# Gate rows of two mixers: a load from DRAM in place of products of ones with diagonals

### What is the reference?

```python
def trunk_layer(x, cond, mod_w, mod_b, norm_mix_g, norm_ffn_g, moe_params, mixer_fn):
    mod = (jax.nn.silu(cond) @ mod_w + mod_b).reshape(cond.shape[0], 6, D_MODEL)
    shift_m, scale_m, gate_m, shift_f, scale_f, gate_f = [mod[:, i, None, :] for i in range(6)]
    h = rmsnorm(x, norm_mix_g) * (1.0 + scale_m) + shift_m
    out, ctx_tensors = mixer_fn(h)
    x = x + gate_m * out
    h = rmsnorm(x, norm_ffn_g) * (1.0 + scale_f) + shift_f
    x = x + gate_f * hier_moe(h, *moe_params)
    return x, ctx_tensors
```

### Which lines change?

The gates of the two mixers no longer use diagonals. TensorE transposes the 16 gate columns of a layer (8 chunks, two token kinds) into 16 partitions of one bank, ScalarE copies them to a staging tile, stores them with two DMAs of 4 KB into a DRAM tensor, waits for both, and issues one load that reads the 8 KB for every partition (1 MB) into `gate_row`. The gates of the two mixtures of experts keep the diagonals.

```diff
+        gate_d = [nc.dram_tensor(f"gate_d{l}", [2, D], F32).ap() for l in range(2)]
...
+            def turn_gates(l):
+                pe.wait_ge(mod_ready, (3, 5)[l])
+                pe.transpose(PS[0:2 * KD, 3, 0:P], modc[:, l, 16:16 + KD, :].rearrange("p k c -> p (k c)"), ident
+                             ).then_inc(gate_turned, 1)
...
                 if n == 7:
                     pe.wait_ge(rest_loaded, 32)
-                    gate_rows(0, (3, 4, 3, 4), [0])
                 if n == 8:
-                    pe.wait_ge(gate_copied, 2)
-                    gate_rows(0, (3, 4, 3, 4), [1])
+                    turn_gates(0)
...
                 elif kind == "gate":
-                    gate_rows(2, [3, 4, 5, 6])
+                    turn_gates(1)
                 elif kind == "turn":
                     if a == 0:
-                        pe.wait_ge(gate_copied, 12)
+                        pe.wait_ge(gate_staged, 2)
...
+            def gate_to_memory(l):
+                act.wait_ge(gate_turned, l + 1)
+                act.activation(gate_stage[l], PS[0:2 * KD, 3, 0:P], ACT.Copy).then_inc(gate_staged, 1)
+                act.wait_ge(gate_staged, l + 1)
+                for c in range(2):
+                    act.dma_start(gate_d[l][c].rearrange("(k p) -> k p", p=P), gate_stage[l][c:2 * KD:2, :]).then_inc(gate_stored, 16)
+
+            def gate_from_memory(l):
+                act.wait_ge(gate_stored, 32 * l + 32)
+                act.dma_start(gate_row.rearrange("p a b -> p (a b)"),
+                              gate_d[l].rearrange("c d -> (c d)").unsqueeze(0).to_broadcast([P, 2 * D])).then_inc(gate_loaded, 16)
...
-                if n == 3 * TT - 1:
-                    gate_copies(0, (3, 4), range(2))
...
-            gate_copies(0, (3, 4), range(2, 4))
+            gate_to_memory(0)
+            gate_from_memory(0)
             for i in range(KH):
                 act.wait_ge(qk_copied, 3 * TT)
                 act.dma_start(new_v[i], vv[:, 0, i, :]).then_inc(kv_out, 16)
...
                 elif kind == "gate":
-                    gate_copies(2, [3, 4, 5, 6])
+                    gate_to_memory(1)
+                    gate_from_memory(1)
...
                 if n == 5:
                     mod_columns(0, 1, 2, 4, [])
-                    gate_diag(0)
...
-            dve.wait_ge(gate_copied, 4)
+            dve.wait_ge(gate_loaded, 16)
...
-            gate_diag(2)
...
                     if OUT_NO[ev] == 1:
-                        dve.wait_ge(gate_copied, 12)
+                        dve.wait_ge(gate_loaded, 32)
```

More of the change, by code:

```diff
@@ L362, in backbone_kernel @@
         oT = slot(5)[:, 0:QH * NT].rearrange("p (a b) -> p a b", a=QH)
-        diag_0 = slot(5)[:, 0:2 * D].rearrange("p (c k j) -> p c k j", c=2, k=KD)
         tm = tmp2.rearrange("p a b c -> p (a b c)")
@@ L391, in backbone_kernel @@
         smask_v = smask.rearrange("p a b c -> p (a b c)").rearrange("p (a b) -> p a b", a=TT)
-        diag_1 = sg1[1].rearrange("p a b c -> p (a b c)")[:, 0:2 * D].rearrange("p (c k j) -> p c k j", c=2, k=KD)
-        diags = [diag_0, diag_f, diag_1, diag_f]
         par_loaded, x_loaded, cache_loaded = sem("par_loaded"), [sem(f"x_loaded{t}") for t in range(TT)], sem("cache_loaded")
@@ L438, in backbone_kernel @@
         st_loaded = [sem("st_loaded0"), sem("st_loaded1")]
+        gate_turned, gate_staged, gate_stored, gate_loaded = map(sem, (
+            "gate_turned", "gate_staged", "gate_stored", "gate_loaded"))
+        gate_stage = [tm[0:2 * KD, 2048:2048 + P], cond.rearrange("p a b -> p (a b)")[0:2 * KD, 0:P]]
         y_ready, y_stored, fg_loaded = sem("y_ready"), sem("y_stored"), sem("fg_loaded")
@@ L643, in back_to_h, with gate_rows @@
                     mm.then_inc(hback_mm, 1)
-            def gate_rows(s, banks, chunks=range(2)):
+            def gate_rows(l, banks, chunks=range(2)):
                 for c in chunks:
-                    pe.wait_ge(diag_ready, 2 * s + c + 1)
+                    pe.wait_ge(diag_ready, 2 * l + c + 1)
                     for half in range(2):
                         pe.matmul(PS[:, banks[2 * c + half], :], ones,
-                                  diags[s][:, c, 4 * half:4 * half + 4, :].rearrange("p a b -> p (a b)"),
+                                  diag_f[:, c, 4 * half:4 * half + 4, :].rearrange("p a b -> p (a b)"),
                                   start=True, stop=True).then_inc(gate_mm, 1)
+            def turn_gates(l):
+                pe.wait_ge(mod_ready, (3, 5)[l])
+                pe.transpose(PS[0:2 * KD, 3, 0:P], modc[:, l, 16:16 + KD, :].rearrange("p k c -> p (k c)"), ident
+                             ).then_inc(gate_turned, 1)
             def project(lhs, rhs, out, ks=range(KD)):
@@ L721, in _ @@
             pe.wait_ge(glu_done, CB)
-            pe.wait_ge(gate_copied, 4)
             pe.wait_ge(qkT_copied, 3 * TT)
@@ L985, in pair @@
                     if p == 2:
-                        pe.wait_ge(gate_copied, 4 * s + 4)
+                        pe.wait_ge(gate_copied, 4 * l + 4)
                     mm, W = up(0, p, gate_half)
@@ L1006, in pair @@
                     if p == 1:
-                        gate_rows(s, (0, 1, 2, 3), [0])
+                        gate_rows(l, (0, 1, 2, 3), [0])
                         pe.wait_ge(gath_copied, 2 * g + 4)
-                        gate_rows(s, (0, 1, 2, 3), [1])
+                        gate_rows(l, (0, 1, 2, 3), [1])
                     pe.wait_ge(hidT_copied, g + 1)
@@ L1269, in first_evac, with gate_copies @@
                         a.then_inc(hT_act, 1)
[L1271 to L1275, removed]
+            def gate_copies(l, banks):
+                for i in range(4):
+                    act.wait_ge(gate_mm, 4 * l + i + 1)
+                    act.activation(gate_row[:, i // 2, (i % 2) * 512:(i % 2) * 512 + 512], PS[:, banks[i], :],
+                                   ACT.Copy).then_inc(gate_copied, 1)
+            def gate_to_memory(l):
[8 more added lines that the diff above has]
+                              gate_d[l].rearrange("c d -> (c d)").unsqueeze(0).to_broadcast([P, 2 * D])).then_inc(gate_loaded, 16)
             act.sem_inc(ov_stored, 16)
@@ L1459, in pair @@
                     if p == 1:
-                        gate_copies(s, (0, 1, 2, 3))
+                        gate_copies(l, (0, 1, 2, 3))
                     if p == PAIRS - 1:
@@ L1569, in _ @@
                     bank, part = UNTIL[ev] % 3, int(a[1])
-                    if a == "f1" and b == 0:
-                        act.wait_ge(gate_mm, 12)
                     if a[0] == "q":
@@ L1574, in _ @@
                         if part == 0:
-                            act.wait_ge(gate_copied, 8)
+                            act.wait_ge(gate_copied, 4)
                     dst = {"q": qtok, "k": ktok, "v": v1[part % 2]}.get(a[0])
@@ L1660, in experts @@
                 pool.wait_ge(h_stored, 16 * TT * (l + 1))
-                pool.wait_ge(gate_copied, 8 * l + 8)
+                pool.wait_ge(gate_copied, 4 * l + 4)
                 for p in range(BY_ROWS[l], PAIRS):
@@ L1795, in first_norm, with gate_diag @@
                             j.then_inc(hT_dve, 1)
[L1797 to L1801, removed]
+            def gate_diag(l):
+                for c in range(2):
+                    dve.tensor_tensor(diag_f[:, c, :, :], ident.unsqueeze(1).to_broadcast([P, KD, P]),
+                                      modc[:, l, 40:40 + KD, c].unsqueeze(2).to_broadcast([P, KD, P]),
                                       ALU.mult).then_inc(diag_ready, 1)
@@ L2093, in pair @@
                         dve.wait_ge(expert_free[0], 2 * base + 1)
-                        gate_diag(s)
+                        gate_diag(l)
                     dve.wait_ge(silu_done, g + 1)
@@ L2104, in gate_result @@
                         if p == DIRECT:
-                            dve.wait_ge(gate_copied, 4 * s + 4)
+                            dve.wait_ge(gate_copied, 4 * l + 4)
                             dve.wait_ge(pair_stored, 16 * DIRECT * (l + 1))
```

### Where does the old version spend its time?

One profiled execution on the slowest core, in us unless ns is written; L12 is line 12 of the kernel. 1 busy time (PEld: TensorE's weight loads), 2 busy tenths in 40 slices (PEclk: granted clock), 3 DMA queues, 4 the chain that ended last, 5 costly groups with the idle time before them and its releaser, 6 DMA issues. The chain is left out here.

```text
span 1327.9 us, 14437 instructions
## 1 busy us (share of the span) xinstructions
PE 1231.3 (93%) x5628; PEld 679.1 (51%) x5628; DVE 518.7 (39%) x1017; ACT 300.6 (23%) x715; POOL 134.3 (10%) x142
## 2 busy tenths in 40 slices
PE   4999989998999889989999999999999989999986
PEld 2543346445544333345767756776676455453332
DVE  1275666135100002645434646545565551000035
ACT  2122354123111111124122122311222241111112
POOL 0069900000000001001101000001000000000010
PEclk8999999999999999999999999999999999999999
DMA  9849997365999996632232322332234859999995
GB/s 380 347 174 367 371 420 291 129 259 216 403 426 426 424 427 276 295 128 79 72 120 72 143 80 82 124 129 78 79 143 169 345 198 400 428 426 425 426 423 227
DMA packets 35957, 346.11 MB, mean 261 GB/s; under 512 B 3985, under 2 KB 9361, under 8 KB 16529
## 3 DMA queue, kind: packets, MB, share of 16 engines
q1 hardware_dynamic: 23328, 315.37, 58.1%
q0 software_dynamic: 5040, 18.35, 3.5%
q10 hardware_dynamic: 7488, 11.01, 2.3%
HBM read 326.10 MB, written 18.61 MB: 260 GB/s over the span
## 5 line engine op out<-in xcount | busy, mean ns | idle before, releaser
L656 PE MATMUL PS<-ring,hT 128*128 128x512 f32 x432 | 190.8, 595 | 0.0
L872 PE MATMUL PS<-ring,hT 128*64 128x512 f32 x736 | 165.6, 593 | 11.8 <-issue 8.1
L656 PEld LDWEIGHTS PS<-ring,hT 128*128 128x128 f32 x432 | 81.4, 191 | 98.8 <-issue 98.0
L872 PEld LDWEIGHTS PS<-ring,hT 128*64 128x64 f32 x736 | 59.7, 137 | 113.4 <-issue 107.0
L1085 PE MATMUL PS<-ring 128*128 128x256 f32 x480 | 108.7, 379 | 1.2 <-ACT ring L1536 1.2
L892 PE MATMUL PS<-ring,area 128*64 128x512 f32 x400 | 91.5, 605 | 7.7 <-DMA ring<-moe_w_down 6.2
L1085 PEld LDWEIGHTS PS<-ring 128*128 128x128 f32 x480 | 91.1, 190 | 14.0 <-issue 1.6
L2097 DVE TENSOR_TENSOR area<-area,PS 128x512 f32<-128x512 f32 x16 | 11.0, 688 | 205.9 <-PE PS L872 205.9
L1066 PE MATMUL PS<-ring,area 128*128 128x512 f32 x192 | 83.8, 593 | 3.8 <-ACT area L1624 3.8
L1085 PE MATMUL PS<-ring,hT 128*128 128x256 f32 x360 | 82.6, 379 | 0.0
L872 PE MATMUL PS<-area,hT 128*64 128x512 f32 x272 | 68.1, 608 | 12.3 <-issue 10.8
(11 more groups left out here) (311 smaller groups left out, 1502.0 us busy)
## 6 DMA issues: line engine op xcount, KB each, us to landing
ring<-moe_w_down SPq DMA_DIRECT2D x25, 2048.0 KB, 19.4
ring<-mod_w SPq DMA_DIRECT2D x24, 2048.0 KB, 11.6
ring<-moe_w_up SPq DMA_DIRECT2D x24, 2048.0 KB, 14.5
ring<-moe_w_gate SPq DMA_DIRECT2D x22, 2048.0 KB, 13.9
ring<-in_w SPq DMA_DIRECT2D x20, 2048.0 KB, 7.6
area<-moe_w_up SPq DMA_DIRECT2D x8, 2048.0 KB, 15.0
area<-moe_w_gate SPq DMA_DIRECT2D x8, 2048.0 KB, 14.3
ring<-out_w SPq DMA_DIRECT2D x7, 2048.0 KB, 8.9
```

The source lines that it names most:

```text
L656: mm = pe.matmul(out, lhs(k), rhs(k), start=k == 0, stop=k == KD - 1)
L872: mm = pe.matmul(PS[64 * e:64 * e + 64, j, :], gT[:, 4 * half + k, 64 * e:64 * e + 64], w[e][k], start=half == 0 and k == 0, stop=half == ...
```

### How long did it take before?

| | before |
|---|---|
| median of 3 runs | 1328.21 us (1327.89 to 1332.15) |
| profiled execution: its time, its span | 1329.8 us, 1327.9 us |
| mean granted TensorE clock | 0.989 of full speed |
| TensorE busy, weight loads | 1231.3 us (93%), 679.1 us |
| VectorE, ScalarE, GpSimd busy | 518.7, 300.6, 134.3 us |
| read from and written to DRAM | 326.10 MB, 18.61 MB |

### What happened to the run time?

The kernel now needs 0.62% more time.

| | before | after |
|---|---|---|
| median (19 runs each) | 1327.65 us (1323.66 to 1332.15) | 1335.89 us (1332.74 to 1341.18) |
| ratio of the runs | | 1.0062, 95% interval 1.0053 to 1.0072 |
| profiled execution: time, span | 1329.8, 1327.9 us | 1337.87, 1336.1 us |
| mean granted TensorE clock of that execution | 0.989 | 0.976 |

What follows compares the result with a forecast made beforehand. Around both gates the program was taken to wait for engines, not weights. Layer 0's 2.4 us loss minus layer 1's 3.2 us gain made -0.8 us, so 1327.4 us, range 1322.5 to 1334.5.

Steps and rivals of the forecast that it cites:

- Attention opens: Layer 0: attention starts later by -1.8 - 1.9 + 0.6 + 1.5 + 4, about 2.4 us.
- Layer 1: Layer 1's gate: four products of 3.4 us become one 0.2 us transpose; 3.2 us gained, the wait hidden behind 7.03 us of projection.
- the queues quiet there: Layer 1's gate: DMA queues taken as quiet, where 128 KB on a quiet queue had taken 2.2 us.
- The small stores in layer 0: ScalarE ahead of attention: two stores and one load, about 1.5 us to issue, and an estimated 4 us until the stores land.
- The way to slower that was named: Small stores queue behind weight packets for 11.8 us, adding 7.8 us, giving 1335.2 us; chance of any slower result 0.25.
- What was taken as free: VectorE's diagonals were in its idle time; the two 1 MB loads have over 100 us until their use.

### Why was the prediction wrong?

Main cause of the outcome: in layer 0, ScalarE waits for its two small stores right where TensorE needs its copies of the transposed queries and keys. Attention opens 5.0 us late, where the prediction had 2.4 us, and after 9.93 us of idle TensorE runs some 24 us of attention's start at half clock (1.2 in place of 2.4 GHz), which costs another 6.2 us, for which the prediction had nothing. Layer 1 gives 3.3 us back: 5.0 + 6.2 - 3.3 = 7.9 us, against 8.2 us measured.

The two sums below count, in the profiled execution of each kernel, from the end of the eighth projection's modulation (153.72 us before, 150.64 us after) to ScalarE's first transposed copy, and to SyncE's first load of expert weights behind attention. The clock is the mean over all runs; the last column follows the ratio of the runs, with its 95% interval.

| kernel | to the first copy | to the expert load | mean clock | against before |
|---|---|---|---|---|
| before | 14.9 us | 67.8 us | 0.989 | |
| the change | 19.9 | 78.9 | 0.979 | +8.2 us (7.0 to 9.6) |
| change, load behind the copies | 14.0 | 72.0 | 0.979 | +2.4 (0.0 to 4.8) |
| change, ten useless products during the wait | 19.7 | 72.5 | 0.983 | +5.2 (3.1 to 7.3) |
| both of these (four products) | 13.8 | 68.2 | 0.985 | +1.1 (-0.9 to 2.9) |
| before, and ScalarE busy 3.94 us longer | 18.6 | 74.7 | 0.983 | +10.5 (7.8 to 13.3) |
| change, issues spread among the heads | 9.9 | 64.3 | 0.987 | -6.9 (-9.3 to -4.5) |

Point by point:

- **Layer 1: right.** The prediction put the gain at 3.2 us, since one transpose stands for products of 3.4 us and the projection behind it, 7.03 us, hides the wait. The trace shows 3.3 us; with the gate of layer 1 changed alone the kernel took 2.8 us less (0.5 to 5.0). It held by little. The prediction called the queues quiet there, and they were not: SyncE had issued a weight load 0.41 us ahead of the stores, the DMA engines were busy 82% of the time, and the stores took 6.93 us. TensorE went on 0.56 us before ScalarE was free.
- **The small stores in layer 0: mis-sized.** The prediction allowed about 1 us for the issues and 4 us for the landing. From the first issue to the load's issue the trace has 7.64 us: two issues of 1.22 and 0.62 us, then 5.8 us of wait, with the DMA engines 94% busy. So attention opens 5.0 us later than before from the same point, where 2.4 us were forecast. The Trainium skill, page "DMA: Bandwidth & Descriptors", section "Rules for kernel authors", advises to issue a DMA early and wait for it late; the trace agrees, with 7.64 us paid where the wait follows the issue at once, and none on this path where it follows 14 heads later.
- **The clock: the term that was missing.** The sum took every later stage as unchanged. But the start of attention is a chain of short steps between three engines, and at half clock each of TensorE's steps in it is longer: the delay grows from 5.0 us at the first copy to 11.1 us at the expert load (78.9 - 67.8). With TensorE kept at work through the same wait, the clock stayed at 1.00 and the delay at the expert load was the 4.7 us it had at the first copy. With ScalarE held busy 3.94 us longer in the old kernel, and no DMA added, the clock fell too; the delay was 3.7 us at the first copy, 6.9 us at the expert load, and 10.5 us in all. The growth follows the time at half clock: 6.2 us for some 24 us (the change), 5.2 for 17 (load behind the copies), 3.2 for 10 (ScalarE held busy), 1.6 for 3 to 4 (load behind the copies and four products; issues spread) and none for none (ten products). The Trainium skill, page "TensorE: Matmul & The Clock Gate", section "HAM oscillation — how this bites in real kernels", tells of matmul loops whose waits for DMA put the array back to half clock; the trace agrees, with 0.56 of full clock around and behind this one wait.
- **The way to slower that was named:** stores that land as late as the 64 KB store, 11.8 us, for 1335.2 us. The time, 1335.89 us, came out near that by coincidence, and not by that way: the stores were 2.6 us later than allowed for, and the clock did the rest.
- **What was taken as free shows no price:** VectorE's diagonals and the two 1 MB loads. With all transfers of the change kept and only ScalarE's issues moved, the kernel is 6.9 us faster than before; its trace gives 3.4 us at the expert load (67.75 - 64.32) and 3.3 us in layer 1. No run takes the loads or the diagonals alone.

One traced execution per kernel does not carry such a sum alone, and that 7.9 us meets 8.2 us is in part luck. In its trace the change is 3.1 us ahead of before already when SyncE issues a load shortly ahead of all this (150.77 us against 153.85 us; up to there the kernels do the same), and it loses 3.7 us in the experts of layer 1 (from their first load to the end 316.0 us, before 312.3 us), where they do the same again.

The runs' clocks give a second way. Taken kernel by kernel, a run whose mean clock was lower by 0.001 took about 0.6 us longer (a line fitted to 134 runs, so an estimate). The change ran 0.010 lower than before, which makes about 6 us, as the trace has it. Late first copy, price of the clock and layer 1's 3.3 us then give, in the order of the table, +7.9, +1.8 and +5.1 us, and -7.5 us for the issues spread, against +8.2, +2.4, +5.2 and -6.9 us measured. Two rows miss by about 3 us: the kernel with the load moved and four products (-2.0 against +1.1 us) and the one with ScalarE held busy (+7.2 against +10.5 us); why stays open. That the clock falls behind TensorE's idle, and does so without any added DMA traffic, is shown; its price is known to a few us.

### What carries over to other kernels?

A load that reads what a store has just written makes an in-order engine stand still for the store's whole landing, here 7 to 8 us for two stores of 4 KB: put work that other engines need ahead of the wait, and the wait where nothing hangs on that engine. When a step makes TensorE idle ahead of a stage of short dependent steps, count the idle, and then what the stage loses at the lower clock (here 6.2 us over some 24 us); the trace of before shows the groups that would stretch (one of 1.92 us became 3.64 us). A DMA issue is also work: four to six in a row on ScalarE held the transposed copies up by 2 to 4 us, and with them spread among the heads attention opened 4.1 us earlier than with the load alone moved (9.9 against 14.0 us).

### What did the runs show of the hardware?

- Of two 4 KB stores from 8 partitions each, the first cost ScalarE 1.22 us to issue and the second 0.62 us; the four 64 KB stores behind them took 0.44 to 0.50 us each.
- Two such stores took 7.64 us from the first issue to release with the DMA engines busy 94% of that time, and 6.93 us in layer 1, with 82%.
- The clock fell behind a TensorE idle of 9.93 us, but also behind 4.0 us (about 17 us at half clock there) and 5.5 us (about 10 us); with 1.7 us, before the change, it did not. It fell for 3 to 4 us among attention's heads, too, in two kernels in which TensorE had waited at most about 1 us ahead of attention (0.89 in one stretch; 0.91 and 0.97 in two).
